# Building the first pass's convolution tap blocks on VectorE during the gates, inside the buffer of x's second half

### What is the reference?

```python
h = rmsnorm(x, g_mix[i]); proj = h @ w_in[i]
zq, zf, zi, zog, zglu, zga, zgb = jnp.split(proj, SPLITS, axis=-1)
o = hgrn2_recurrence(q, k_in, zi, log_f)          # mixer A: 4 heads, q/k/log_f from the gates zq, zf
y_a = (rmsnorm(o) * silu(zog)) @ w_br_a[i]
u = glu(zglu + b_glu[i])                          # mixer B: 512 channels
u = causal_dwconv(u, conv_w[i], conv_b[i])        # 31 taps per channel
y_b = silu(layernorm(u, ln_g[i], ln_b[i])) @ w_br_b[i]
x = x + (sigmoid(zga) * y_a + sigmoid(zgb) * y_b) @ w_out[i]
x = x + gated_conv_mlp(rmsnorm(x)); x = x + gate * (p[i] @ w_ple_proj[i])
```

### What was edited?

Groups 0 to 13 of the first pass are built by VectorE at four places among the gates and kept in the SBUF of x's second half, 16 blocks of 128x128 bf16 in each channel block's 4 KB. The convolution reads them there and the store to scratch goes out from there. Groups 14 and 15 are built in the ring as before, both on VectorE. The transfers of the identity and of layer 0's tap weights are issued earlier. x's second half, loaded before ahead of the first gates, is loaded after the layer norm's read of the first pass, behind a wait for the convolution's products and the stores.

```diff
         load_x(0, 1)
+        P.dma("pool", lambda e: e.dma_start(out=i32.ap, in_=const_d[:, 768:800]), out_t=i32)
+        P.dma("pool", lambda e: e.dma_start(out=cwv[0].ap.rearrange("p g m -> p (g m)"), in_=cwv_d[0, :, :]), out_t=cwv[0])
         P._wait("pool", landed(xt[3][0][1]))
...
+        NXT = 14
+        xtap = [Tl(None, "xtap%d" % g) for g in range(NXT)]
+
+        def xblk(i, n):
+            v = x_sb[:, i // 16, T:2 * T].bitcast(BF16)
+            return v[:, i % 16 * 128:(i % 16 + n) * 128]
+
+        def xsegs(g):
+            i, end = g * NLAG, (g + 1) * NLAG
+            while i < end:
+                n = min(end, (i // 16 + 1) * 16) - i
+                yield i - g * NLAG, i, n
+                i += n
+
+        def xtap_build(g):
+            for m0, i, n in xsegs(g):
+                tt(xtap[g], xblk(i, n).rearrange("p (m c) -> p m c", c=32), i32, i32.ap.unsqueeze(1).to_broadcast([128, n * PH, 32]),
+                   cwv[0], cwv[0].ap[:, g, m0 * PH:(m0 + n) * PH].unsqueeze(2).to_broadcast([128, n * PH, 32]), ALU.mult)
+
+        def xtap_store(g):
+            P.dmas([("sp", lambda e, m0=m0, i=i, n=n: e.dma_start(out=dg_t[0][g].ap[:, m0 * 128:(m0 + n) * 128], in_=xblk(i, n)))
+                    for m0, i, n in xsegs(g)], dg_t[0][g], [xtap[g]])
...
             if early:
                 unit(0, 0)
                 unit(1, 0)
+                for g in range(3):
+                    xtap_build(g)
                 start_norm(1)
+                for g in range(3, 5):
+                    xtap_build(g)
                 both((0, 0), (1, 0))
                 unit(0, 1)
                 unit(1, 1)
+                for g in range(5, 7):
+                    xtap_build(g)
                 both((0, 1), (1, 1))
                 unit(2, 0)
                 unit(2, 1)
+                xtap_build(7)
                 both((2, 0), (2, 1))
                 for j in range(8):
                     pv = gate_mm(j % 4, j // 4, "v")
                     cp(Vtok[j], Vtok[j].ap, pv, pv.ap)
+                    if 8 + j < NXT:
+                        xtap_build(8 + j)
...
             def get_dg(g):
                 d = dgP[g % NDG]
-                if l == 0 and hf == 0:
-                    build_taps(l, g, d, "pool" if g % 2 == 0 else "dve")
+                if early and g < NXT:
+                    xtap_store(g)
+                elif early:
+                    build_taps(l, g, d, "dve")
...
-                        d = dgP[g % NDG]
+                        inx = early and g < NXT
+                        d = xtap[g] if inx else dgP[g % NDG]
                         for m in range(NLAG):
-                            mm(pc, pc.ap[:, j * TAU:(j + 1) * TAU], d, d.ap[:, m * 128:(m + 1) * 128],
+                            mm(pc, pc.ap[:, j * TAU:(j + 1) * TAU], d, xblk(g * NLAG + m, 1) if inx else d.ap[:, m * 128:(m + 1) * 128],
...
             to_channels(2)
+            if early:
+                P._wait("sp", {"pe": P.cnt["pe"]})
+                for g in range(NXT):
+                    P._wait("sp", landed(dg_t[0][g]))
+                load_x(1, 0)
+                load_x(1, 1)
...
         start_norm(0)
-        P._wait("sp", landed(pcs["og", 3]))
-        load_x(1, 0)
-        load_x(1, 1)
-        P.dma("pool", lambda e: e.dma_start(out=i32.ap, in_=const_d[:, 768:800]), out_t=i32)
...
-        for l in range(DEPTH):
+        for l in range(1, DEPTH):
             P.dma("pool", lambda e, l=l: e.dma_start(out=cwv[l].ap.rearrange("p g m -> p (g m)"), in_=cwv_d[l, :, :]), out_t=cwv[l])
```

### Where does the old version spend its time?

The page is one execution under the profiler, slowest core; times in us unless marked ns, Lnnn a source line. Parts: engine busy times, 40 slices in busy tenths (PEclk is TensorE's granted clock), DMA queues, the critical chain, the costliest instruction groups (busy, mean ns, idle before and its releaser), DMA issues.

```text
span 2137.3 us, 29042 instructions; the slowest of 8 cores (2109.4 to 2137.3 us)
## 1 busy us (share of the span) xinstructions
PE 2050.9 (96%) x10048; PEld 966.0 (45%) x10048; DVE 1402.7 (66%) x1879; ACT 1077.2 (50%) x1324; POOL 136.9 (6%) x230
## 2 busy tenths in 40 slices
PE   6988999899999999999999899989999999999996
PEld 1454444544444444444444644455444444444442
DVE  5587356853698629976767745585359962898367
ACT  3455146551577318751456632666147740876145
POOL 1021000100000000000000100011000000000000
PEclk8887999999999999999999999999999999999998
DMA  9643552664443564357555474175444355435534
GB/s 175 142 115 104 80 84 40 158 127 72 74 79 54 92 96 80 63 83 158 90 86 84 128 144 79 25 154 132 85 80 79 54 92 88 80 63 86 93 58 158
DMA packets 66781, 203.96 MB, mean 95 GB/s; under 512 B 7623, under 2 KB 24647, under 8 KB 53710
## 3 DMA queue, kind: packets, MB, share of 16 engines
q0 software_dynamic: 28832, 155.05, 43.3%
q1 hardware_dynamic: 37806, 47.06, 7.1%
HBM read 316.71 MB, written 26.24 MB: 160 GB/s over the span
## 4 chain that ended last, share of the span: by engine, by line
PE 86%; DVE 4%; ACT 4%; DMA 3%; issue 3%; SPq 0%; DVEq 0%; ACTq 0%; POOL 0%; POOLq 0%
PE ps L309 85%; ACT arena L318 3%; DMA arena<-scr_dg 2%; DVE arena L326 1%; DVE arena L322 1%; ACT L318 1%; DMA arena<-scr_n 1%; DVE arena L710 0%; DMA scr_n<-arena 0%; DMA x_sb<-xT 0%; DVE S L322 0%; DMA scr_dg<-arena 0%; SPq L992 0%; PE ps L740 0%; DMA scr_u<-arena 0%
## 5 line engine op out<-in xcount | busy, mean ns | idle before, releaser
L309 PE MATMUL ps<-h_sb,ws_sb 128*128 128x512 bf16 x5376 | 1215.2, 385 | 13.0 <-DVE h_sb L326 6.3
L309 PEld LDWEIGHTS ps<-h_sb,ws_sb 128*128 128x128 bf16 x5376 | 529.7, 99 | 660.5 <-issue 82.3
L309 PE MATMUL ps<-arena,ws_sb 128*128 128x512 bf16 x2816 | 634.7, 381 | 4.7 <-DMA arena<-scr_n 4.7
L318 ACT ACTIVATE arena<-ps 128x1024 bf16<-128x1024 f32 (+4 forms) x493 | 402.2, 833 | 424.1 <-PE ps L309 409.4
L326 DVE SCALAR_TENSOR_TENSOR arena<-arena,cv_sb 128x1024 f32<-128x1024 bf16 x352 | 432.2, 1280 | 46.6 <-ACT arena L318 44.9
L309 PEld LDWEIGHTS ps<-arena,ws_sb 128*128 128x128 bf16 x2816 | 276.2, 98 | 339.5 <-issue 16.2
L318 ACT ACTIVATE arena<-ps,cv_sb 128x1024 f32<-128x1024 f32 (+2 forms) x272 | 264.0, 972 | 101.4 <-PE ps L309 60.3
L318 ACT ACTIVATE arena<-x_sb 128x1024 bf16<-128x1024 f32 (+1 forms) x128 | 116.0, 920 | 377.1 <-DVE x_sb L322 261.2
L322 DVE TENSOR_TENSOR arena<-arena 128x1024 bf16<-128x1024 f32 (+3 forms) x252 | 247.5, 1003 | 15.1 <-ACT arena L318 9.7
L318 ACT ACTIVATE arena<-arena 128x512 f32<-128x512 f32 (+3 forms) x257 | 201.6, 810 | 31.3 <-DVE arena L326 13.7
L326 DVE SCALAR_TENSOR_TENSOR arena<-arena,ps 128x1024 f32<-128x1024 f32 x66 | 80.6, 1221 | 195.3 <-PE ps L309 181.6
(11 more groups left out here) (59 smaller groups left out, 674.5 us busy)
## 6 DMA issues: line engine op xcount, KB each, us to landing
ws_sb<-w_up POOLq DMA_DIRECT2D x40, 1024.0 KB, 10.7
ws_sb<-w_in POOLq DMA_DIRECT2D x37, 1024.0 KB, 12.1
ws_sb<-w_down POOLq DMA_DIRECT2D x32, 704.0 KB, 8.4
arena<-scr_dg POOLq DMA_DIRECT2D x48, 288.0 KB, 4.7
scr_dg<-arena SPq DMA_DIRECT2D x32, 288.0 KB, 3.9
x_sb<-xT SPq DMA_DIRECT2D x32, 256.0 KB, 9.3
ws_sb<-w_br POOLq DMA_DIRECT2D x8, 1024.0 KB, 14.1
ws_sb<-w_out POOLq DMA_DIRECT2D x8, 1024.0 KB, 12.7
```

Of the source, the lines that this page charges most:

```text
L309: P.op("pe", lambda e: e.matmul(out_ap, l_ap, r_ap, start=start, stop=stop), reads=[l_t, r_t], writes=[out_t], inc=inc)
L318: P.op("act", lambda e: e.activation(out=out_ap, in_=in_ap, func=func, **kw), reads=[in_t] + list(rd), writes=[out_t])
```

### How fast was the old version?

| what | value |
|---|---|
| time, median of 3 | 2121.59 us (2119.17 to 2392.03) |
| profiled execution, its time / its span | 2138.86 us / 2137.3 us (slowest of 8 cores, 2109.4 to 2137.3) |
| TensorE busy | 2050.9 us, 96% of the span |
| VectorE / ScalarE / GpSimd busy | 66% / 50% / 6% |
| chain that ended last: TensorE / VectorE / ScalarE / DMA | 86% / 4% / 4% / 3% |
| a 256 KB transfer of x, issue to landing (median of 32) | 9.3 us |
| a 1024 KB block of `w_br`, issue to landing (median of 8) | 14.1 us |

### What happened to the run time?

The kernel needs nearly the same time, 0.49% less.

| | before | after |
|---|---|---|
| time, median of 8 runs | 2122.94 us | 2114.20 us |
| ratio of after to before, 95% interval | | 0.9951 [0.9937, 0.9964], about 10 us less |
| spans of the 8 cores in the profiled execution | 2109.4 to 2137.3 us | 2099.0 to 2106.0 us |
| VectorE / GpSimd busy on the profiled core | 1402.7 / 136.9 us | 1403.7 / 117.1 us |

What follows compares the result with a forecast made beforehand. TensorE was taken to bound the kernel nearly everywhere, but VectorE the stretch of convolution and recurrence. A gain of 10 less 2.5, about 8 us, gave 2113 us, between 2103 and 2122 us 8 times in 10.

Steps and rivals of the forecast that it cites:

- About 10 us in the stretch: Where the first pass's convolution and recurrence run together: the stretch ends about 10 us earlier without most tap builds.
- The shed build work: In that stretch: a net six VectorE builds leave, six times 1.35 us, about 8 us.
- The inflation beside GpSimd: In that stretch: VectorE's operations take longer while GpSimd builds; removing this saves some 4 us.
- TensorE would lose most of its idle time there: In that stretch: TensorE, idle 10.9 us in total while VectorE sets the pace, loses most of that.
- Only the three builds ahead of the norm lie on the path: Before the second token block's norm: three builds hold VectorE about 4 us, of which 2 to 3 us come through.
- The rest of the gates was said to be free: Among the gates, where TensorE leads: fourteen builds, 20 us of VectorE work, cost little beyond the three before the norm.
- The named danger: While the branches' weight blocks load: x's 4.2 MB takes 33 us, TensorE waits some 15 us, giving 2129 us.
- the costs: Among the gates: 2.5 us taken off the 10 us gain, for the builds ahead of the second block's norm.

### Why was the prediction right?

The forecast was 2113 us, and the kernel took 2114.20 us, with a ratio of 0.9951 [0.9937, 0.9964] to before. **The main cause of the gain: the stretch in which the first pass's convolution and recurrence run together was paced by VectorE, and it lost VectorE's builds and the slowdown by GpSimd's builds. It went from 84.5 to 70.9 us, the median of the cores.** Moving only GpSimd's eight groups took 6.2 us off it, moving only VectorE's eight 7.1, and the whole change 13.6. Loading x's second half late, alone, left the stretch at 84.6 us and made the kernel slower (ratio 1.0024). Single-core figures below are of core 5, the fastest core before.

- **"About 10 us in the stretch" was right in kind and too small; it measured 13.6.** The shed build work was sized well: six builds at 1.35 us, about 8. The inflation beside GpSimd was put at 4 us. By the groups of VectorE on core 5 it was 7.8: the state's eight multiplies 9.1 against 5.5 us, the other two-input groups 9.3 against 7.7 and 8.0 against 6.8, the eight builds 12.2 against 10.8. With every build on VectorE in the ring of four buffers, these slowdowns vanished, and the eight builds more still made the stretch only 2.7 us longer. That TensorE would lose most of its idle time there was too much: 20.75 us on core 5 fell to 10.99. The forecast was read from core 2, whose products ran at a clock of 0.74 to 0.81 and filled time in which other cores were idle (14.75 us idle in its stretch). Some of the gain shows in TensorE's busy time instead, which fell by 3.0 us on core 5, with the granted clock of the stretch at 1.00, which is 2.4 GHz, instead of a mean of 0.96; in the kernel before it had fallen to 0.93 in windows in which TensorE was busy only 18.62 and 16.16 of 25 us. That the clock rose because TensorE waits less is argued; no run parts the two.

- **"Only the three builds ahead of the norm lie on the path" was wrong.** The norm of the second token block moved by 0.9 us, not 2 to 3 (by 1.3 where kernels run in one session are compared). In the kernel before, VectorE had waited 2.6 us for TensorE between its squares of that norm on core 2, and in the new order 0.4 us of that wait is left. The rest of the gates was said to be free, since TensorE leads there; it lengthened by 3.5 us, all of it in the last part of the gates, from the last product of the projection to V, the recurrence's values, to the output gate's last product (the V stage, 13.8 us against 10.4). There the last head's gate products wait for the evacuations of V, VectorE's copies out of PSUM. Before, VectorE started them at 76.92 us, ahead of the first of these products at 78.62; after, only at 82.74, when V's last product had ended, and it then made builds between them. TensorE's timeline on core 5 after shows the waits (start, duration, what, idle before):

```profile
83.57 1.89 PE L309 MATMUL ps<-h_sb,ws_sb 128*128 128x512 bf16 x8 [1.97 <-DVE arena L338]
85.70 3.75 PE L309 MATMUL ps<-h_sb,ws_sb 128*128 128x512 bf16 x16 [0.24 <-DVE arena L338]
89.69 3.75 PE L309 MATMUL ps<-h_sb,ws_sb 128*128 128x512 bf16 x16 [0.24 <-DVE arena L338]
```

  With the builds left out and a constant in their place, the same part of the timeline on core 5 has no wait:

```profile
68.04 13.98 PE L309 MATMUL ps<-ws_sb,h_sb 128*128 128x512 bf16 x64
81.85 16.35 PE L309 MATMUL ps<-h_sb,ws_sb 128*128 128x512 bf16 x75
```

  Most of it is VectorE's backlog and not the place of the builds. With eight builds and none near V, the V stage still took 12.4 and 12.5 us. With the six builds moved behind V's evacuations it took 12.1, and the gates became 1.5 us shorter but the following stretch 3.0 longer. So 20 us of VectorE work cost about 4 us, 0.9 of it ahead of the norm.

- **The named danger, that x's late load delays what is needed next, did not come.** The load was as slow as feared: its 16 transfers took a median of 31.7 us from issue to landing on core 5, near the 33 us of the prediction. But TensorE waited at most 1.3 us for a weight block there, not 15. On core 5 after (waits of TensorE from 165 to 280 us), two waits on transfers stand where before had none:

```profile
PE ps L309 <- DMA arena<-scr_n: 1.3, 1, 1.3
PE ps L309 <- DMA ws_sb<-w_in: 1.3, 1, 1.3
```

  Over the eight cores these waits are no longer than before (0.3 to 2.6 us on four cores after, 0.3 to 2.3 on three before). So it is not shown that the load is why the first pass takes about 1 us more behind the stretch. Loaded late alone, x made the slowest core 5 us slower by the ratio (2 to 8 by its interval), but the mean of the cores only 1.5.

- **Two errors cancelled, and to that extent the number was luck.** The gain was taken 3.6 us too small and the costs 2.9 us too small (2.5 against 5.4), which is why 8 us was forecast and the first pass ended 8.5 us earlier. The mean of the eight cores of the whole kernel is 8.7 us shorter (2105.0 us, against 2113.7 for the kernel before in a later session).

### What carries over to other kernels?

Where VectorE paces a stretch, count a GpSimd helper twice: once for what it takes over and once for how long it makes VectorE's two-input operations. Here GpSimd's eight builds cost the stretch nearly as much as VectorE's own eight (6.2 against 7.1 us). Work moved from such a stretch into one where TensorE leads is not free either: add up VectorE's work to the next place where TensorE waits for it, and expect the price there. And moving a load to a later place need not help: the late load by itself was a loss. Last, with eight cores of which the slowest counts, a gain of a few us is better read from the mean of the cores and from the stages than from the whole time.

### What did the runs show of the hardware beyond that?

- A one-input copy of the f32 state to bf16 can be held beside GpSimd's builds as well, not only operations with two SBUF inputs. On core 5 before, the four copies took 428 ns each. With only VectorE's eight builds moved, three of the four took 0.43 us and one 2.31, while GpSimd built. This is the row (group of VectorE: busy us, mean ns), and below it the same copy on core 2 before, beside GpSimd's builds from 158.20 to 168.56 us:

```profile
L338 DVE CAST arena<-S 128x512 bf16<-128x512 f32 x4 | 3.6, 899 | 0.4
```

```profile
166.68 2.16 DVE L338 CAST arena<-S 128x512 bf16<-128x512 f32 x1
```

- GpSimd needs 14.04 us to fill eight blocks of 128x2048 bf16 with a constant, 1.76 us each; the first weight transfers, which it issues next, start behind it. The row of its timeline with the fill in place of the builds, core 5:

```profile
1.06 14.04 POOL L341 MEMSET x_sb<- 128x2048 bf16 x8 [0.36 <-POOLq L180]
```

- In one and the same execution, cores 2 and 3 of the kernel before ran from 50 to 225 us at a granted 0.68 to 0.81, between TensorE's levels of 1.2 and 2.4 GHz, while the other six had 1.00, the upper level, from 50 to 100 us and again from 175 to 200. On core 2 the engine had been busy 19.26 us of the 25 before that, at a mean of 0.70; core 5 had been busy 19.21 us at a mean of 0.86. From the gates' start to the output gate's last product core 2 took 60.6 us and core 5 50.3. Stage times of one core can differ for that reason alone, so a stage is better compared as a median over cores.
